# GpSimd forms the low parts of the eleven down projections of a feed-forward part, VectorE those of the gate and up projections

## The chip, the core and the metric

The kernel runs on one core of a Trainium2 chip. A core has TensorE (matrix products), VectorE and ScalarE (work on elements), GpSimd (a programmable engine that can work on elements too), and SyncE, whose queue issues the loads here. Each has its own instruction stream, and they meet only at semaphores. The metric is the device time of one execution in microseconds (us), as the median of several runs.

## What is computed

Two network blocks follow each other on 256 tokens of width 1024, in fp32. The change lies in the last part of the second block, a feed-forward with a short convolution along the tokens (`D_FF` is 2816):

```python
def conv_ffn(h, w_up, conv_w, w_down):
    a, g = jnp.split(dwconv(h @ w_up, conv_w), 2, axis=-1)
    return (jax.nn.silu(g) * a) @ w_down

# second_block, its end
h2 = modulate_2(rmsnorm_2(x, norm2_g[l]), mod[3][:, None], mod[4][:, None])
x = x + mod[5][:, None] * conv_ffn(h2, w_up[l], ffn_conv_w[l], w_down[l])
```

## The kernel before

**Two-part products.** In the feed-forward part each fp32 operand is held as two fp32r tiles: a high part (the value rounded by a copy to fp32r) and a low part (the value minus the high part). A product is three passes, `PASSES = ((0, 0), (0, 1), (1, 0))`: high with high, high with low, low with high. So each weight tile has to be split before TensorE can use it.

**Tiling.** The 2816 hidden columns are taken as 11 pairs of 128 (`FF_PAIRS`). For each pair i there are three weight tiles of 128 x 2048 (1 MB): `ff_a` and `ff_g` (two 128-column slices of `w_up`, 48 matmuls each) and `ff_down` (256 rows of `w_down`, 48 matmuls). These 33 tiles are numbered n = 0 to 32 in the order in which TensorE uses them: a0, g0, a1, g1, d0, a2, g2, d1, and so on to a10, g10, d9, d10. From pair 1 on, tile 3i + 1 is the down tile of pair i - 1. The down products add up over all pairs in four PSUM banks that stay open to the end.

**The way of a weight tile.** SyncE loads it into `ring`, which has 6 slots (line 1240; `reuse` waits for the value in `freed` of the tile 6 places earlier). ScalarE's `high(n)` (line 1687) copies it into the high half of `w_parts[:, n % 3]`, once TensorE is done with tile n - 3, which had that buffer. VectorE's `low(n)` (line 2481) subtracts that high part from the ring tile and writes the low half. It counts up `low_ready`, for which TensorE's `split` waits. The same count frees the ring slot.

**What orders the work.** Each engine's order is written out by hand. `SPLIT_AT[i]` gives the three tiles that ScalarE and VectorE split in pair i: 3i + 2 after the second of the pair's four up results, 3i + 3 after the fourth, and 3i + 4, a down tile, after the hidden values. In pair 0 the first two entries are tiles 3 and 4 (d0), and in pair 10 only tile 32 (d10) is left, as the first. Within a pair VectorE does, for each of the four 128 x 256 up results j, the three taps of the convolution (lines 1723 and 1728, called from 2490 to 2492), and then for q = 0 and 1 the gated product, its high part (line 2502) and its low part (line 1719). These are what `ff_hidden` counts, and the down product of pair i waits for `ff_hidden` 2i + 2. ScalarE takes the up results out of PSUM (line 1286) and forms a tanh (line 1701). TensorE runs a(i), g(i), d(i - 1) (lines 1193 and 1204) and ends with d9 and d10 one behind the other.

**The end.** When the down products are finished, VectorE adds the gated result to x in eight instructions (line 1728), TensorE turns it (line 1226), ScalarE copies it out of PSUM and SyncE stores it. GpSimd has no program of its own: four memsets at the start are all it does.

Of the kernel before, what the change touches and what calls it, by code (L numbers as in the profile page):

```python
# [8 lines left out]
F32 = mybir.dt.float32  # L9
F32R = mybir.dt.float32r  # L10
ALU = mybir.AluOpType
# [16 lines left out]
FF_PAIRS = D_FF // 256  # L28
# [44 lines left out]
RING = 6  # L73
# [94 lines left out]
def build(nc, A, out):  # L168
# [73 lines left out]
    SLOTS = list(plan())  # L242
    MOE_AT = [next(i for i, (what, arg) in enumerate(SLOTS) if what == "moe" and arg[0] == layer) for layer in range(2)]
    freed = {}

    with ExitStack() as ctx:
        def sb(name, shape):
            return ctx.enter_context(nc.sbuf_tensor(name, shape, F32))
# [3 lines left out]
        def sem(name):  # L252
            if name not in sems:
                sems[name] = ctx.enter_context(nc.semaphore(name))
            return sems[name]


        ring = sb("ring", [P, RING, SLOT])
# [28 lines left out]
        with nc.sbuf_tensor("parts", [P, MOE_PARTS], F32R) as parts:  # L287
            h_parts = parts[:, 0:2 * KT * T].rearrange("p (o k t) -> p o k t", o=2, k=KT)
            he_parts = parts[:, 2 * KT * T:(2 * KT + 2 * FT) * T].rearrange("p (o f t) -> p o f t", o=2, f=FT)
            w_parts = parts[:, PARTS - 4 * SLOT:FF_PARTS].rearrange("p (b o n) -> p b o n", b=3, o=2)  # L290
# [128 lines left out]

        SPLIT_AT = [(3, 4, None)] + [(3 * i + 2, 3 * i + 3, 3 * i + 4) for i in range(1, FF_PAIRS)]  # L420
        LOWS = 2 * len(MOE_SPLIT)
        marks = {}


# [36 lines left out]
        block = ctx.enter_context(nc.Block())  # L461
# [3 lines left out]
        def _(pe):  # L465
# [635 lines left out]
            for hd in range(A_H):  # L1101
                for t in range(TT):
                    n = 2 * hd + t
# [72 lines left out]
            def split(what, kt):  # L1176

                g, n = slot[0], len(ff_used)
                assert SLOTS[g][0] == what
                pe.wait_ge(sem("low_ready"), LOWS + n + 1)  # L1180
                freed[g] = (sem("low_ready"), LOWS + n + 1)
                slot[0] += 1
                return [w_parts[:, n % 3, o].rearrange("p (k n) -> p k n", k=kt) for o in range(2)]

            def up(what, first=False):
                w = split(what, KT)
                for m in range(2):
                    ps = to_act.fill(pe)
                    for k in range(KT):
                        if first and m == 0:  # L1190
                            pe.wait_ge(sem("h_split"), k + 1)
                        for i, (a_, b_) in enumerate(PASSES):
                            ins = pe.matmul(ps[:, 0:T], w[a_][:, k, m * P:(m + 1) * P], h_parts[:, b_, k, :],  # L1193
                                            start=k == 0 and i == 0, stop=k == KT - 1 and i == 2)
                    close(to_act, ins)
                ff_used.append((to_act.ready, to_act.n))

            def down(i):
                w = split("ff_down", 2)
                pe.wait_ge(sem("ff_hidden"), 2 * i + 2)  # L1200
                for q in range(2):
                    for m in range(KT):
                        for a_, b_ in PASSES:
                            ins = pe.matmul(banks[4 + m // 2][:, (m % 2) * T:(m % 2 + 1) * T],  # L1204
                                            w[a_][:, q, m * P:(m + 1) * P], f_parts[:, b_, i % 2, q, :], start=False,
                                            stop=i == FF_PAIRS - 1 and q == 1 and a_ == 1, skip_group_check=True)
                        if i == FF_PAIRS - 1 and q == 1 and m % 2:
                            ins.then_inc(sem("ff_done"), 1)
                if i < FF_PAIRS - 1:
                    ins.then_inc(sem("ff_down_used"), 1)  # L1210
                ff_used.append((sem("ff_down_used"), i + 1))
# [61 lines left out]
        def _(act):  # L1273
# [8 lines left out]
            def take(dst, src=None, func=ACT.Identity, n=T, parts=P, done=None, **kw):  # L1282

                ps = tiles.read(act)
                view = ps[0:parts, 0:n] if src is None else src(ps)
                act.activation(dst, view, func, **kw).then_inc(tiles.taken, 1)  # L1286
                tiles.step()
                if done is not None:
                    act.wait_ge(tiles.taken, tiles.n)
# [330 lines left out]
            for hd in range(A_H):  # L1620
                for t in range(TT):
                    n = 2 * hd + t
# [54 lines left out]
            ff0 = len(SLOTS) - 3 * FF_PAIRS  # L1677
# [25 lines left out]
            for t in range(TT):  # L1703
                for half in range(2):
                    take(o_tok[:, t, half * 512:(half + 1) * 512], n=512, done=True)


        @block.vector
        def _(dve):
# [168 lines left out]
            def experts(layer):  # L1878
# [172 lines left out]
                for half in range(2):  # L2051
                    for j in range(4 * half, 4 * half + 4):
                        ps = take()
                        took(dve.tensor_copy(xg[:, 1, j, :], ps))
                    low("gate", 0, 0, half)
                for n in range(12):
                    rank, i = SPLIT_TURNS[n]
                    if n:
                        low("gate", rank, i, 0)
                        low("gate", rank, i, 1)  # L2060
# [302 lines left out]
            for hd in range(A_H):  # L2363
                for t in range(TT):
                    n = 2 * hd + t
# [108 lines left out]
            ff0 = len(SLOTS) - 3 * FF_PAIRS  # L2474

            def low(n):

                if n is None or n >= 3 * FF_PAIRS:
                    return
                dve.wait_ge(sem("high_ready"), LOWS + n + 1)  # L2480
                dve.tensor_tensor(w_parts[:, n % 3, 1, :], ring[:, (ff0 + n) % RING, :],  # L2481
                                  w_parts[:, n % 3, 0, :].bitcast(F32), sub).then_inc(sem("low_ready"), 1)
# [56 lines left out]
```

## Time and profile before

| | |
|---|---|
| median of 3 runs | 1944.4 us (1943.58 to 1946.43) |
| the profiled execution, its own time | 1949.44 us |
| its span, first to last instruction | 1947.6 us |
| TensorE matmul busy | 1828.3 us, 94% of the span |
| VectorE busy | 1056.6 us, 54% |
| ScalarE busy | 733.3 us, 38% |
| GpSimd busy | 0.2 us, 4 instructions |
| line 2481, low parts in the feed-forward part | 33 instructions, 75.4 us |
| line 1687, high parts in the feed-forward part | 33 instructions, 62.8 us |

The profile is of one execution, 5.0 us above the median. Shares over the whole span mix stages with different limits. The feed-forward part is the last stage, about 1743 to 1943 us, and the rows further down are of that stretch. In a timeline row the first number is the start and the second the time covered by the instructions that it merges; in brackets stands the idle time of that engine ahead of them and what ended it. Matmuls are pipelined, so a TensorE row that is busy without a gap shows that nothing held it up. "PEclk" is the share of TensorE's full clock that was granted.

### The profile page before, as it was taken

The page shows a single profiled execution, that of the slowest core. Times are in us where ns is not written, and L with a number is a line of the kernel's source. Part 1 is how long each engine was busy: PE and PEld are TensorE (multiplying, and loading weights), DVE is VectorE, ACT ScalarE, POOL GpSimd, SP SyncE. Part 2 cuts the span into 40 slices and gives each one's busy share as a digit, 9 for nine tenths or more (in the row PEclk, how much of TensorE's full clock was granted, in tenths as well). Part 3 has the DMA queues.
Part 4 walks back from the last instruction along what each step waited for, and adds up shares of the span by engine and source line. Part 5 has one row for each costly group of instructions (what it writes and reads, how often), then busy time and mean ns, then how long its engine had stood idle before and what let it go on. Part 6 is the DMA issues. An engine that isn't in the chain of part 4 may idle for free.

```text
span 1947.6 us, 22802 instructions
## 1 busy us (share of the span) xinstructions
PE 1828.3 (94%) x9181; PEld 1409.1 (72%) x9181; DVE 1056.6 (54%) x1561; ACT 733.3 (38%) x944; POOL 0.2 (0%) x4
## 2 busy tenths in 40 slices
PE   6999999999998989999999989998798899989998
PEld 3786677767777756777677756766445767779998
DVE  1332644447884336544478744037923663438886
ACT  3212433334662415322446640126624333034443
POOL 0000000000000000000000000000000000000000
PEclk9999899998999998999999989999899999989999
DMA  9847666687984696577868902335422222345550
GB/s 360 266 136 260 236 238 259 260 324 259 365 319 136 198 320 258 197 277 285 333 244 333 341 22 87 108 109 194 130 65 65 87 87 87 110 148 176 193 174 23
DMA packets 178593, 392.92 MB, mean 202 GB/s; under 512 B 11317, under 2 KB 102056, under 8 KB 162104
## 3 DMA queue, kind: packets, MB, share of 16 engines
q1 hardware_dynamic: 176814, 389.58, 56.4%
q10 hardware_dynamic: 1674, 1.88, 0.3%
q8 instruction: 73, 1.20, 0.3%
q14 instruction: 32, 0.26, 0.0%
HBM read 390.39 MB, written 1.05 MB: 201 GB/s over the span
## 4 chain that ended last, share of the span: by engine, by line
PE 85%; DVE 8%; ACT 3%; DMA 2%; issue 1%; SPq 0%; DVEq 0%; ACTq 0%
PE bank L493 20%; PE bank L767 18%; PE bank L795 9%; PE bank L1193 7%; PE bank L503 4%; PE bank L598 4%; PE bank L1204 3%; PE bank L779 3%; PE bank L558 3%; DVE work L1728 2%; DMA ring<-in_ada_w_dram 2%; PE bank L1149 2%; PE bank L810 1%; PE bank L515 1%; DVE parts L1978 1%
## 5 line engine op out<-in xcount | busy, mean ns | idle before, releaser
L1978 DVE TENSOR_TENSOR parts<-ring,parts 128x2048 fp32r<-128x2048 f32 x144 | 329.1, 2290 | 168.4 <-ACT parts L1424 167.4
L767 PE MATMUL bank<-parts 128*128 128x512 f32 x1536 | 369.1, 399 | 8.0 <-issue 4.7
L493 PE MATMUL bank<-hh,ring 128*128 128x256 f32 (+1 forms) x1408 | 369.5, 422 | 6.1 <-ACT hh L1329 3.7
L1424 ACT ACTIVATE parts<-ring 128x2048 fp32r<-128x2048 f32 x144 | 275.2, 1917 | 228.6 <-PE bank L767 162.3
L767 PEld LDWEIGHTS bank<-parts 128*128 128x128 f32 x1536 | 292.5, 192 | 77.7 <-issue 17.0
L493 PEld LDWEIGHTS bank<-hh,ring 128*128 128x128 f32 x1408 | 268.6, 192 | 106.4 <-issue 76.4
L1286 ACT ACTIVATE work<-bank 128x256 f32<-128x256 f32 (+3 forms) x223 | 98.3, 445 | 518.2 <-PE bank L493 254.1
L795 PE MATMUL bank<-parts 128*128 128x512 f32 x768 | 179.4, 391 | 3.7 <-DVE parts L2003 3.7
L795 PEld LDWEIGHTS bank<-parts 128*128 128x128 f32 x768 | 143.4, 188 | 36.7 <-DVE parts L2003 4.1
L1193 PE MATMUL bank<-parts 128*128 128x256 f32 x1056 | 131.1, 287 | 7.6 <-DVE parts L2481 7.6
L1193 PEld LDWEIGHTS bank<-parts 128*128 128x128 f32 x1056 | 130.1, 196 | 8.4 <-DVE parts L2481 8.4
L1728 DVE SCALAR_TENSOR_TENSOR work<-work 128x256 f32<-128x256 f32 (+5 forms) x99 | 63.1, 638 | 71.9 <-ACT work L1567 32.6
L598 PE MATMUL bank<-work,ring 128*128 128x256 f32 x384 | 83.6, 380 | 2.5 <-DVE work L1723 1.4
L503 PE MATMUL bank<-ring,hh 128*128 128x256 f32 x384 | 84.4, 380 | 0.0
L598 PEld LDWEIGHTS bank<-work,ring 128*128 128x128 f32 x384 | 72.7, 190 | 13.1 <-DVE work L1723 1.8
L503 PEld LDWEIGHTS bank<-ring,hh 128*128 128x128 f32 x384 | 72.4, 190 | 11.9 <-issue 2.3
L1719 DVE TENSOR_TENSOR work<-work 128x256 f32<-128x256 f32 (+10 forms) x120 | 68.5, 571 | 21.1 <-ACT work L1516 8.3
L2481 DVE TENSOR_TENSOR parts<-ring,parts 128x2048 fp32r<-128x2048 f32 x33 | 75.4, 2291 | 7.4 <-ACT parts L1687 6.9
L1728 DVE SCALAR_TENSOR_TENSOR work<-work,cols 128x256 f32<-128x256 f32 (+1 forms) x144 | 76.2, 529 | 5.1
L1323 ACT ACTIVATE work<-x 128x256 f32<-128x256 f32 x56 | 21.8, 413 | 135.6 <-DVE x L1801 126.9
L1687 ACT ACTIVATE parts<-ring 128x2048 fp32r<-128x2048 f32 x33 | 62.8, 1909 | 23.6 <-PE bank L1204 23.6
L558 PE MATMUL bank<-ring,cond 128*32 128x512 f32 x384 | 52.1, 660 | 13.8 <-DMA ring<-in_ada_w_dram 9.5
(273 smaller groups left out, 1779.9 us busy)
## 6 DMA issues: line engine op xcount, KB each, us to landing
ring<-in_moe_w_gate_dram SPq DMA_DIRECT2D x64, 1024.0 KB, 6.5
ring<-in_moe_w_up_dram SPq DMA_DIRECT2D x64, 1024.0 KB, 7.4
ring<-in_moe_w_down_dram SPq DMA_DIRECT2D x64, 1024.0 KB, 6.8
ring<-in_ada_w_dram SPq DMA_DIRECT2D x48, 1024.0 KB, 7.3
ring<-in_w_in_dram SPq DMA_DIRECT2D x32, 1024.0 KB, 5.9
ring<-in_w_mod_dram SPq DMA_DIRECT2D x24, 1024.0 KB, 5.7
ring<-in_w_up_dram SPq DMA_DIRECT2D x22, 1024.0 KB, 5.1
ring<-in_gla_w_in_dram SPq DMA_DIRECT2D x12, 1024.0 KB, 7.7
```

What stands on the lines that cost most here:

```text
L493: ins = pe.matmul(ps[:, 0:n], w[:, k, m * P:(m + 1) * P], rhs(k), start=k == 0, stop=k == kt - 1)
L503: ins = pe.matmul(ps[:, 0:256], src(k, t), w[:, k, :], start=k == 0, stop=k == KT - 1)
L558: ins = pe.matmul(ps[32 * j:32 * j + 32, :], lhs, w[:, j, :], start=half == 0, stop=half == 1)
L598: ins = pe.matmul(ps[:, 0:T], w[:, k, m * P:(m + 1) * P], rhs(k), start=k == 0, stop=k == KT - 1)
L767: ins = pe.matmul(bank[:, :], xg[:, a_, k, tile * P:(tile + 1) * P], w[b_][:, j, :], start=k == 0 and n == 0, stop=k == KT - 1 and n == 2)
L795: ins = pe.matmul(y_bank(rank, b, n)[:, :], he_t[:, b, a_, q * P:(q + 1) * P], w[b_][:, j, n * 512:(n + 1) * 512], start=i == 0 and q == 0 ...
L1193: ins = pe.matmul(ps[:, 0:T], w[a_][:, k, m * P:(m + 1) * P], h_parts[:, b_, k, :], start=k == 0 and i == 0, stop=k == KT - 1 and i == 2)
L1286: act.activation(dst, view, func, **kw).then_inc(tiles.taken, 1)
L1424: act.activation(moe_w[:, n % 3, 0, :], ring[:, g % RING, :], ACT.Identity)\
L1728: v(dve.scalar_tensor_tensor(out=o, in0=i0, scalar=sc, in1=i1, op0=op0, op1=op1), done)
L1978: dve.tensor_tensor(moe_w[:, n % 3, 1, :], ring[:, (MOE_AT[layer] + AT[key]) % RING, :], moe_w[:, n % 3, 0, :].bitcast(F32), sub).then_inc ...
L2481: dve.tensor_tensor(w_parts[:, n % 3, 1, :], ring[:, (ff0 + n) % RING, :], w_parts[:, n % 3, 0, :].bitcast(F32), sub).then_inc(sem("low_re ...
```

## The change

GpSimd gets a program: for each of the 11 down tiles it waits until ScalarE's high part is there and does the subtraction that line 2481 did, with the same operands, and counts `down_low`. VectorE's `low` skips the down tiles and keeps the 22 of the gate and up projections. TensorE's wait in `split`, and with it the wait that frees the ring slot, goes by `down_low` for a down tile and by `low_ready` with a new count for the others.

```diff
+        FF_KINDS = [what == "ff_down" for what, _ in SLOTS[len(SLOTS) - 3 * FF_PAIRS:]]
+        FF_NTH = [FF_KINDS[:n].count(kind) for n, kind in enumerate(FF_KINDS)]
...
-                pe.wait_ge(sem("low_ready"), LOWS + n + 1)
-                freed[g] = (sem("low_ready"), LOWS + n + 1)
+                low = ((sem("down_low"), FF_NTH[n] + 1) if what == "ff_down" else
+                       (sem("low_ready"), LOWS + FF_NTH[n] + 1))
+                pe.wait_ge(*low)
+                freed[g] = low
...
+        @block.gpsimd
+        def _(pool):
+
+            ff0 = len(SLOTS) - 3 * FF_PAIRS
+            for n in range(3 * FF_PAIRS):
+                if FF_KINDS[n]:
+                    pool.wait_ge(sem("high_ready"), LOWS + n + 1)
+                    pool.tensor_tensor(w_parts[:, n % 3, 1, :], ring[:, (ff0 + n) % RING, :],
+                                       w_parts[:, n % 3, 0, :].bitcast(F32), ALU.subtract).then_inc(sem("down_low"), 1)
...
-                if n is None or n >= 3 * FF_PAIRS:
+                if n is None or n >= 3 * FF_PAIRS or FF_KINDS[n]:
                     return
```

VectorE's order before, from the end of pair 9 into pair 10; line 2481 is the low part, here of d9 and then of d10, with the taps of two up results (lines 1723 and 1728) between them:

```order
L1719 TENSOR_TENSOR parts<-work,parts 128x256 [waits dve_step]
L2481 TENSOR_TENSOR parts<-ring,parts 128x2048 [waits high_ready,ff_hidden]
L1723 TENSOR_SCALAR work<-work,cols 128x256 [waits act_tile_taken]
L1728 SCALAR_TENSOR_TENSOR work<-work,cols 128x256 [waits dve_step] x2
L1723 TENSOR_SCALAR work<-work,cols 128x256 [waits act_tile_taken,ff_conv]
L1728 SCALAR_TENSOR_TENSOR work<-work,cols 128x256 [waits dve_step] x2
L2481 TENSOR_TENSOR parts<-ring,parts 128x2048 [waits high_ready,ff_conv]
```

The same place after the change (line numbers are 15 higher there):

```order
L1734 TENSOR_TENSOR parts<-work,parts 128x256 [waits dve_step]
L1738 TENSOR_SCALAR work<-work,cols 128x256 [waits act_tile_taken,ff_hidden]
L1743 SCALAR_TENSOR_TENSOR work<-work,cols 128x256 [waits dve_step] x2
L1738 TENSOR_SCALAR work<-work,cols 128x256 [waits act_tile_taken,ff_conv]
L1743 SCALAR_TENSOR_TENSOR work<-work,cols 128x256 [waits dve_step] x2
```

Both low parts are gone from VectorE's order, and the taps of pair 10 follow one another. GpSimd's whole order after the change, from the last of its memsets on, holds them with nine others:

```order
L2543 MEMSET const-uint8-127 128x1
L1712 UNCONDITIONAL_BRANCH [waits barrier_Pool_Activation_PE_DVE_SP_gather]
L1719 ISA
L1719 TENSOR_TENSOR parts<-ring,parts 128x2048 [waits high_ready] x11
L246 UNCONDITIONAL_BRANCH
```

The eleven subtractions wait for ScalarE alone, and what stands ahead of them waits for nothing in the feed-forward part.

## Rows read from the trace of the kernel before

**Rows 1.** Busy time in stretches: TensorE, its weight loads, VectorE, ScalarE, GpSimd.
```profile
core 0: us, PE busy (x) PEld busy (x) DVE busy (x) ACT busy (x) POOL busy (x), PEclk, DMA share, GB/s
1768.50:1933.03 164.53, 164.53 (x1374) 164.53 (x1373) 145.97 (x228) 71.83 (x86) 0.00 (x0) 1.00 0.43 144
1812.15:1829.43 17.28, 17.28 (x146) 17.28 (x145) 15.04 (x24) 7.79 (x9) 0.00 (x0) 1.00 0.55 184
```

**Rows 2.** The chain that ended last, its end: start, time, what.
```profile
1916.11 11.52 PE bank L1193 x96
1927.63 11.53 PE bank L1204 x96
...
1939.19 0.49 DVE x L1728
```

**Rows 3.** Timeline of TensorE, one pair: a4 and g4, d3, a5.
```profile
1812.27 11.68 PE L1193 MATMUL bank<-parts 128*128 128x256 f32 x96
1823.79 5.92 PE L1204 MATMUL bank<-parts 128*128 128x256 f32 x48
1829.55 1.72 PE L1193 MATMUL bank<-parts 128*128 128x256 f32 x13
```

**Rows 4.** Timeline of ScalarE: the high part of d3.
```profile
1812.55 1.92 ACT L1687 ACTIVATE parts<-ring 128x2048 fp32r<-128x2048 f32 x1 [2.84 <-PE bank L1204]
```

**Rows 5.** Timeline of VectorE: the low part of d3, and on to that of a5.
```profile
1814.68 2.29 DVE L2481 TENSOR_TENSOR parts<-ring,parts 128x2048 fp32r<-128x2048 f32 x1
1816.89 0.34 DVE L1723 TENSOR_SCALAR work<-work,cols 128x256 f32<-128x256 f32 x1
...
1818.78 0.36 DVE L1723 TENSOR_SCALAR work<-work,cols 128x256 f32<-128x256 f32 x1 [0.51 <-ACT work L1286]
...
1820.58 2.29 DVE L2481 TENSOR_TENSOR parts<-ring,parts 128x2048 fp32r<-128x2048 f32 x1 [0.40 <-ACT parts L1687]
```

**Rows 6.** Groups of VectorE, 1768.50 to 1933.03: busy, mean ns | idle before, releasers.
```profile
L2481 DVE TENSOR_TENSOR parts<-ring,parts 128x2048 fp32r<-128x2048 f32 x28 | 64.2, 2292 | 6.6 <-ACT parts L1687 6.1
L1728 DVE SCALAR_TENSOR_TENSOR work<-work,cols 128x256 f32<-128x256 f32 x80 | 38.8, 485 | 2.8
L1728 DVE SCALAR_TENSOR_TENSOR work<-work 128x256 f32<-128x256 f32 x40 | 16.9, 423 | 1.1
L1723 DVE TENSOR_SCALAR work<-work,cols 128x256 f32<-128x256 f32 x40 | 14.0, 350 | 6.7 <-ACT work L1286 6.4
L1719 DVE TENSOR_TENSOR parts<-work,parts 128x256 fp32r<-128x256 f32 x20 | 8.5, 425 | 0.7
L2502 DVE CAST parts<-work 128x256 fp32r<-128x256 f32 x20 | 5.9, 295 | 0.7
```

**Rows 7.** Timeline: low part of d0, and the last pair on ScalarE, VectorE and TensorE.
```profile
1762.92 2.29 DVE L2481 TENSOR_TENSOR parts<-ring,parts 128x2048 fp32r<-128x2048 f32 x1 [0.41 <-ACT parts L1687]
...
1922.25 1.91 ACT L1687 ACTIVATE parts<-ring 128x2048 fp32r<-128x2048 f32 x1
...
1924.26 2.29 DVE L2481 TENSOR_TENSOR parts<-ring,parts 128x2048 fp32r<-128x2048 f32 x1 [0.40 <-ACT parts L1687]
...
1926.47 0.35 DVE L1723 TENSOR_SCALAR work<-work,cols 128x256 f32<-128x256 f32 x1
...
1927.47 11.68 PE L1204 MATMUL bank<-parts 128*128 128x256 f32 x96
...
1928.22 0.35 DVE L1723 TENSOR_SCALAR work<-work,cols 128x256 f32<-128x256 f32 x1 [0.36 <-ACT work L1286]
...
1932.60 0.43 DVE L1719 TENSOR_TENSOR parts<-work,parts 128x256 fp32r<-128x256 f32 x1
```

**Rows 8.** Timeline: a memset of GpSimd at the start, and the smallest of VectorE.
```profile
0.24 0.10 POOL L2528 MEMSET const-float32-0.0<- 128x1 f32 x1 [0.24 <-issue]
...
1732.35 0.06 DVE L2465 MEMSET work<- 128x4 f32 x1
```

**Rows 9.** Timeline of SyncE: the load of d3, issued when d1's slot came free.
```profile
1784.39 0.37 SPq L1240 DMA_DIRECT2D ring<-in_w_down_dram  x1
```

## Prediction

> **What bounds the kernel now.** I first looked at which engine is never idle in the feed-forward part. In the 164.53 us from the last hidden value of pair 0 to that of pair 10, TensorE is busy for all 164.53 us, at a granted clock of 1.00, which is the upper of its levels, 2.4 GHz; VectorE is busy for 145.97 us and GpSimd not at all [rows 1]. The chain of work that ended last says the same: it runs through TensorE's lines 1193 and 1204 piece by piece to 1939.2 us, and only then over VectorE's last additions [rows 2]. So before the change nothing waits for VectorE here, and work taken from it gains nothing by itself. What can move the time is a new lateness. It needs two margins.
>
> The first is that of a down tile. ScalarE has the high part of d3 at 1812.55 + 1.92 = 1814.47 us [rows 4], VectorE the low part at 1814.68 + 2.29 = 1816.97 us [rows 5], and TensorE takes the tile up at 1823.79 us [rows 3]. The low part may be ready 9.32 us after the high part and is ready after 2.50 us; 6.8 us are spare. A pair of TensorE's work takes 17.28 us [rows 1].
>
> The second is the end. The last hidden value is done at 1932.60 + 0.43 = 1933.03 us. TensorE does d9 and d10 in one piece of 11.68 us from 1927.47 us, of which d9 takes 11.68 - 5.92 = 5.76 us; so d10 starts at 1933.23 us [rows 3, 7]. The spare time there is 0.2 us. Anything that makes VectorE later than it is now at the end moves the end.
>
> **What the change removes.** VectorE loses 11 subtractions. From the start of one to the start of the next instruction is 1816.89 - 1814.68 = 2.21 us [rows 5], so 24 us of VectorE's time go. All of it lay beside TensorE's work, so this is worth 0.
>
> **What it adds.** GpSimd does 11 subtractions of 128 x 2048, each behind ScalarE's high part. The trace has no such instruction on GpSimd. From below the price is VectorE's own, 2.29 us [rows 5]. GpSimd's only rows are memsets of one column, 0.10 us, against 0.06 us for four columns on VectorE [rows 8]; a ratio of 1.7 makes it 3.8 us. If GpSimd fetches its two inputs in turn instead of together, it is two of VectorE's passes, 4.58 us. From above I allow 6 us for the sum and treat more as a rival. I take 4.58 us: the memset's ratio is a floor, since it compares one column with four, and two inputs are what is new. The Trainium skill, GPSIMD Engine Reference, section "Performance versus the Vector engine", measures 4497 ns for an fp32 `tensor_tensor` of N = 2048 against 2293 ns on VectorE; the second agrees with the 2292 ns of [rows 6], the first no row here shows. With that price the sum below would be 12.4 us instead of 13.4 us.
>
> Taken alone, 4.58 us is covered: from 1814.47 us it ends at 1819.1 us, 4.7 us ahead of TensorE. For d10, whose high part is there at 1922.25 + 1.91 = 1924.16 us [rows 7], it ends at 1928.7 us, 4.5 us early.
>
> **What it may take from VectorE.** Here lies the choice. GpSimd's subtraction reads two tiles of SBUF, and VectorE goes on reading SBUF beside it. VectorE's rows tell how much of its access its instructions take. With two inputs, 128 x 256 takes 425 ns and 128 x 2048 takes 2292 ns, that is 1.04 ns a column; with one input 128 x 256 takes 295 ns, and with a column as scalar 350 ns against 485 ns for two inputs [rows 6]. The one-input forms save about 130 ns on 256 columns, half of the time by column, as an engine does that reads one tile through both of the paths that it uses for two. So every VectorE instruction of this stage seems to fill two paths, and a third reader either has a path of its own or takes one of VectorE's. I forecast that it takes one: VectorE stands still while a GpSimd subtraction runs. The Trainium skill, SBUF — State Buffer, section "Who interferes with whom", says this as a rule: the two engines share a pair of ports, VectorE instructions with two SBUF inputs or in a two-port mode contend with a GpSimd instruction that reads SBUF, and whoever comes second waits for the whole of the other. No run so far has both engines at work at once, so the trace neither confirms nor denies it; by that rule the hold is whole, and the time is that of the sum that follows. From the rows alone I hold it for the likelier case by the argument of the two paths, without being able to exclude a path of GpSimd's own.
>
> **The sum with VectorE held.** In the 164.53 us VectorE waits for ScalarE for 6.1 + 6.4 = 12.5 us [rows 6]; those waits can shrink, so its work is 152.0 us. Ten of the subtractions in it go: 152.0 - 10 x 2.21 = 129.9 us. Ten holds come: 129.9 + 10 x 4.58 = 175.7 us, which is 11.2 us more than the 164.53 us that TensorE's work gives it. The eleventh, for d0, stands ahead of this stretch at 1762.92 us, in VectorE's order before the hidden values of pair 0 [rows 7]: 4.58 - 2.21 = 2.4 us more. Together 13.6 us, less the 0.2 us spare at d10: **13.4 us**. Until the lag has eaten the margins TensorE doesn't feel it; after that each pair takes some 0.5 to 1 us longer, and the rest appears at d9 and d10, where no up products lie ahead that TensorE could do meanwhile.
>
> The bounds: the held VectorE fills its time from a price of (164.53 - 129.9)/10 = 3.5 us on. At 2.29 us nothing is added; at 3.8 us it is 3.4 + 1.6 - 0.2 = 4.8 us; at 6 us 25.4 + 3.8 - 0.2 = 29 us. A hold cannot turn into a gain, since TensorE has no wait to lose.
>
> **Edits without a price.** TensorE's waits only change their count. A down tile's ring slot comes free up to some 5 us later; d3's load was issued at 1784.39 us, when d1's slot came free, and its high part begins at 1812.55 us [rows 4, 9], 28 us later. In SyncE's queue the loads behind it wait for later tiles anyway. GpSimd waits for high parts only, has nothing else to do, and its program starts while the first block runs.
>
> **Rivals.** (1) No hold, or a slight one: GpSimd reads beside VectorE, or slows it by less than the 12.5 us of waits can take up. Then d's low part comes 4.7 us early, VectorE is merely freer, TensorE is as full as before, and the time stays: 1944.4 us, from 1943.5 to 1947. For it speaks that TensorE is the bound with 6.8 us spare per down tile; it decides below a held price of about 3.5 us a tile. (2) GpSimd's subtraction takes over 9.32 us, so that TensorE waits for each down tile. At 12 us that is 11 x 2.7 = 29 us with no hold, about 1974 us, and far more with one. The fp32r output is a form of which I have no row on GpSimd; against it stands the memset ratio of 1.7, where four would be needed. (3) Faster by over 3.9 us would need TensorE to have waited for VectorE in this part, and there is no such wait [rows 1].
>
> **How the numbers follow.** The profiled execution has a span of 1947.6 us and a time of 1949.44 us; its sum is 1961.0 us of span. It lies 5.0 us above the median of 1944.4 us, and I carry the difference over to that median: 1944.4 + 13.4 = 1957.8 us. Chances: held 0.55 (1949 to 1973 us for prices of 3.8 to 6 us); no hold or a slight one 0.34; slow GpSimd 0.08; faster 0.03. About 0.2% (3.9 us) is what a measurement of this kernel tells from no change. So faster 0.03, same 0.34, slower 0.63. The two large cases lie on either side of that line, so the range takes both in: 1943 to 1973 us, leaving out the slow GpSimd, the gain and the ends of the held case. The likeliest case's own range is 1949 to 1973 us.
>
> **What would show it.** In the changed kernel's timeline GpSimd should have 11 subtractions of some 4.6 us, or more where they waited for VectorE. The hold is right if VectorE's taps that fall into one of them end late or stand still until it is over, if the taps of pair 10 begin late, if a pair on TensorE takes 17.8 to 18.3 us instead of 17.28 us, and if TensorE shows waits ahead of line 1208 (1204 before), the longest at d9 and d10. If taps run at 485 ns beside GpSimd, the hold is wrong and the time is unchanged. If TensorE waits for line 1719 on GpSimd itself with VectorE idle, GpSimd's price was the mistake. If VectorE has no waits left and TensorE still runs without a gap, the price was under 3.5 us.

## The result, and the profile after

The changed kernel takes 1958.07 us (median of 6 runs, 1955.81 to 1961.6) against 1945.02 us for the kernel before in the same comparison (6 runs): a ratio of 1.0069, with a 95% interval from 1.0056 to 1.0081. That is 13.1 us slower, 11 to 16 us by the interval; forecast were 13.4 us.

First the instructions. These are groups of the feed-forward part of the changed kernel, 1743 to 1955 us: out and in, count | busy us, mean ns | idle before. Lines 1743, 1738, 2517, 1734 and 2496 on VectorE answer to 1728, 1723, 2502, 1719 and 2481 of [rows 6].

```profile
L1208 PE MATMUL bank<-parts 128*128 128x256 f32 x528 | 67.2, 288 | 8.4 <-DVE parts L1734 8.4
...
L1743 DVE SCALAR_TENSOR_TENSOR work<-work 128x256 f32<-128x256 f32 x44 | 61.7, 1403 | 1.9 <-ACT work L1705 0.7
...
L1719 POOL TENSOR_TENSOR parts<-ring,parts 128x2048 fp32r<-128x2048 f32 x11 | 51.0, 4637 | 1879.5 <-ACT parts L1691 1879.5
L2496 DVE TENSOR_TENSOR parts<-ring,parts 128x2048 fp32r<-128x2048 f32 x22 | 50.2, 2292 | 1.0 <-ACT parts L1691 0.4
L1743 DVE SCALAR_TENSOR_TENSOR work<-work,cols 128x256 f32<-128x256 f32 x88 | 42.7, 485 | 3.1
...
L1738 DVE TENSOR_SCALAR work<-work,cols 128x256 f32<-128x256 f32 x44 | 15.5, 352 | 4.9 <-ACT work L1290 3.8
L2517 DVE CAST parts<-work 128x256 fp32r<-128x256 f32 x22 | 10.7, 487 | 0.8
```

GpSimd's eleven subtractions take 4.64 us each. VectorE has 22 instead of 33 subtractions, and yet it waits less than before: 4.9 us ahead of the taps' first instruction (6.7 us in the shorter stretch of [rows 6]). Nearly all of the time went into one group: the SCALAR_TENSOR_TENSOR of the gated product takes 1403 ns on average instead of 423 ns. The CAST goes from 295 to 487 ns on average, by one long instance that is seen below. The taps keep their 485 ns.

A pair shows which ones. The first row is from the chain that ended last (start, time, what), the others are from the timeline.

```profile
1814.54 4.76 DVE work L1743
```

```profile
1814.09 5.20 DVE L1743 SCALAR_TENSOR_TENSOR work<-work 128x256 f32<-128x256 f32 x2
...
1814.38 4.63 POOL L1719 TENSOR_TENSOR parts<-ring,parts 128x2048 fp32r<-128x2048 f32 x1 [13.24 <-ACT parts L1691]
...
1819.32 0.29 DVE L2517 CAST parts<-work 128x256 fp32r<-128x256 f32 x1
...
1821.93 5.99 PE L1208 MATMUL bank<-parts 128*128 128x256 f32 x48 [0.36 <-DVE parts L1734]
...
1831.95 5.20 DVE L1743 SCALAR_TENSOR_TENSOR work<-work 128x256 f32<-128x256 f32 x2
```

GpSimd starts at 1814.38 us and is done at 1819.01 us. The VectorE instruction that comes up meanwhile, at 1814.54 us, needs 0.42 us otherwise; here it lasts 4.76 us and is done at 1819.30 us, 0.29 us after GpSimd. One instruction per subtraction stands still, and the profile counts the standing as busy time of VectorE, not as idle. The same instruction of the next pair starts 1831.95 - 1814.09 = 17.86 us later: VectorE now sets the pace, above the 17.28 us of [rows 1], and the down product waits for its hidden values (line 1734), not for GpSimd's low part.

The end of the stage, timeline:

```profile
1921.57 9.33 POOL L1719 TENSOR_TENSOR parts<-ring,parts 128x2048 fp32r<-128x2048 f32 x2 [13.23 <-ACT parts L1691]
...
1926.52 4.53 DVE L2517 CAST parts<-work 128x256 fp32r<-128x256 f32 x1
...
1933.37 7.49 PE L1208 MATMUL bank<-parts 128*128 128x256 f32 x48 [4.60 <-DVE parts L1734]
...
1941.94 0.42 DVE L1734 TENSOR_TENSOR parts<-work,parts 128x256 fp32r<-128x256 f32 x1
...
1942.51 5.99 PE L1208 MATMUL bank<-parts 128*128 128x256 f32 x48 [1.65 <-DVE parts L1734]
...
1950.64 3.32 PE L1230 MATMUL bank<-con,x 128*128 128x128 f32 x16 [2.14 <-DVE x L1743]
```

GpSimd's last two subtractions run one behind the other and hold two of VectorE's instructions, a gated product and this CAST, between the hidden values of pair 8 and pair 9. TensorE waits 4.60 us ahead of d9 and 1.65 us ahead of d10.

The profiled executions start the stage at different times, so it is best measured from TensorE's first matmul of a0. First two rows of the kernel before, then two of the changed one, the second being the last hidden value of pair 0:

```profile
1746.16 25.95 PE L1193 MATMUL bank<-parts 128*128 128x256 f32 x192 [7.59 <-DVE parts L2481]
...
1941.29 1.97 PE L1226 MATMUL bank<-con,x 128*128 128x128 f32 x16 [2.14 <-DVE x L1728]
```

```profile
1743.60 25.95 PE L1197 MATMUL bank<-parts 128*128 128x256 f32 x192 [7.59 <-DVE parts L2496]
...
1767.77 0.42 DVE L1734 TENSOR_TENSOR parts<-work,parts 128x256 fp32r<-128x256 f32 x1
```

From there the last hidden value is done after 186.9 us before and after 198.8 us now: 11.9 us. Taken to the end of the two spans (1947.6 and 1957.7 us) the lateness is 12.7 us, since in this execution the last transposes also run slower: 3.32 us at a granted clock of 0.56, against 1.97 us at 1.00 before.

### The profile page after: what moved, and what is told of

It is laid out like the page before. It is cut to its first block, busy times and chain, and to the rows that moved or that the text cites. A ratio compares the mean times of both kernels' runs of the same rounds, so it can differ in the third digit from the quotient of the medians.

```text
span 1957.7 us, 22804 instructions
## 1 busy us (share of the span) xinstructions
PE 1827.2 (93%) x9181; PEld 1411.1 (72%) x9181; DVE 1080.0 (55%) x1550; ACT 733.4 (37%) x944; POOL 51.2 (3%) x15
## 4 chain that ended last, share of the span: by engine, by line
PE 76%; DVE 16%; ACT 3%; issue 2%; DMA 2%; SPq 0%; DVEq 0%; ACTq 0%
PE bank L495 19%; PE bank L769 18%; PE bank L797 9%; DVE work L1743 7%; PE bank L505 4%; PE bank L600 4%; PE bank L781 3%; PE bank L560 2%; DMA ring<-in_ada_w_dram 2%; PE bank L1151 2%; PE bank L812 1%; DVE parts L2496 1%; DVE parts L1993 1%; PE bank L517 1%; PE bank L859 1%
## 5 line engine op out<-in xcount | busy, mean ns | idle before, releaser
L1993 DVE TENSOR_TENSOR parts<-ring,parts 128x2048 fp32r<-128x2048 f32 x144 | 329.1, 2291 | 166.5 <-ACT parts L1428 165.5
L1428 ACT ACTIVATE parts<-ring 128x2048 fp32r<-128x2048 f32 x144 | 275.2, 1917 | 230.7 <-PE bank L769 164.4
L769 PEld LDWEIGHTS bank<-parts 128*128 128x128 f32 x1536 | 292.8, 193 | 79.3 <-issue 18.6
L797 PEld LDWEIGHTS bank<-parts 128*128 128x128 f32 x768 | 143.4, 188 | 36.7 <-DVE parts L2018 4.1
L1743 DVE SCALAR_TENSOR_TENSOR work<-work 128x256 f32<-128x256 f32 (+5 forms) x99 | 106.3, 1073 | 72.6 <-ACT work L1571 32.6
L1197 PE MATMUL bank<-parts 128*128 128x256 f32 x1056 | 131.1, 287 | 7.6 <-DVE parts L2496 7.6
L1197 PEld LDWEIGHTS bank<-parts 128*128 128x128 f32 x1056 | 130.1, 196 | 8.4 <-DVE parts L2496 8.4
L1719 POOL TENSOR_TENSOR parts<-ring,parts 128x2048 fp32r<-128x2048 f32 x11 | 51.0, 4637 | 1879.5 <-ACT parts L1691 1879.5
L505 PEld LDWEIGHTS bank<-ring,hh 128*128 128x128 f32 x384 | 72.4, 190 | 11.9 <-issue 2.3
L1208 PE MATMUL bank<-parts 128*128 128x256 f32 x528 | 67.2, 288 | 8.4 <-DVE parts L1734 8.4
L1208 PEld LDWEIGHTS bank<-parts 128*128 128x128 f32 x528 | 65.5, 196 | 10.0 <-issue 9.8
```

The lines of the kernel that those rows point to most:

```text
L505: ins = pe.matmul(ps[:, 0:256], src(k, t), w[:, k, :], start=k == 0, stop=k == KT - 1)
L769: ins = pe.matmul(bank[:, :], xg[:, a_, k, tile * P:(tile + 1) * P], w[b_][:, j, :], start=k == 0 and n == 0, stop=k == KT - 1 and n == 2)
L797: ins = pe.matmul(y_bank(rank, b, n)[:, :], he_t[:, b, a_, q * P:(q + 1) * P], w[b_][:, j, n * 512:(n + 1) * 512], start=i == 0 and q == 0 ...
L1428: act.activation(moe_w[:, n % 3, 0, :], ring[:, g % RING, :], ACT.Identity)\
L1743: v(dve.scalar_tensor_tensor(out=o, in0=i0, scalar=sc, in1=i1, op0=op0, op1=op1), done)
L1993: dve.tensor_tensor(moe_w[:, n % 3, 1, :], ring[:, (MOE_AT[layer] + AT[key]) % RING, :], moe_w[:, n % 3, 0, :].bitcast(F32), sub).then_inc ...
```

## The experiments

The theory, "hold": VectorE stands still while a GpSimd instruction runs that it started behind. Its rivals: "late tile" (GpSimd hands the low parts over too late), "order" (the new order on VectorE or the new waits cost something by themselves).

**The relief without GpSimd.** The low parts of the down tiles are left out:

```diff
-                low = ((sem("down_low"), FF_NTH[n] + 1) if what == "ff_down" else
+                low = ((sem("high_ready"), LOWS + n + 1) if what == "ff_down" else
...
-        @block.gpsimd
...
```

> The changed kernel without GpSimd's subtractions: the low parts of the eleven down tiles are left out, TensorE waits for their high parts and multiplies with what an earlier tile left there. VectorE has the relief, and nobody pays for it. Theory 'hold': nothing stands in VectorE's way and TensorE was the bound: 1945 us, within 0.2%, a pair of 17.28 us. Rival 'order' (the new order on VectorE or the new counts that TensorE waits for cost something by themselves): slower by some of the 13 us. Rival 'VectorE was a bound': faster by more than 4 us.

Measured: 1944.73 us against 1945.54 us, ratio 0.9988 (0.9977 to 0.9999). Eleven subtractions fewer on VectorE are worth 0.1%, if anything. VectorE's relief turns into idle time, as its group of taps shows (34.4 us of idle, nearly all behind ScalarE):

```profile
L1727 DVE TENSOR_SCALAR work<-work,cols 128x256 f32<-128x256 f32 x44 | 15.5, 352 | 34.4 <-ACT work L1290 34.3
```

"Order" falls: the same order on VectorE, with TensorE waiting for the high parts of the down tiles instead of for GpSimd, costs nothing.

**GpSimd's work without its result.** The kernel before, and beside it eleven subtractions that nobody waits for:

```diff
+        @block.gpsimd
+        def _(pool):
+            for n in range(4, 3 * FF_PAIRS):
+                if n == 32 or n % 3 == 1:
...
+                    pool.wait_ge(sem("high_ready"), LOWS + n + 1)
+                    pool.tensor_tensor(f_sq[:, :, :], hh[:, 0:4, :].rearrange("p k (h t) -> p (k h) t", h=2),
+                                       hh[:, 4:8, :].rearrange("p k (h t) -> p (k h) t", h=2), ALU.subtract).then_inc(sem("down_low"), 1)
```

> The kernel before, with VectorE forming all 33 low parts, and beside them 11 subtractions of 128x2048 on GpSimd that nobody waits for: they read two halves of a tile that is not in use any more, write a scratch tile, and start with the down tiles' high parts. Nothing that TensorE needs comes from GpSimd. Theory 'hold' (VectorE stands still while GpSimd subtracts, net 4.34 us each as in the changed kernel's rows: 4.76 us for an instruction that takes 0.42 us otherwise): VectorE's work in the stretch after pair 0 is 152.0 + 10 x 4.34 = 195.4 us against 164.5 us, and 4.3 us for the first: 35 us slower, about 1980 us, and a pair on TensorE of about 20 us. Rival 'late tile' (the change was slow because GpSimd hands over the down tiles' low parts later than VectorE did): no change, 1945 us.

Measured: 1984.11 us against 1945.54 us, ratio 1.0198 (1.0181 to 1.0215), 38.6 us slower. "Late tile" falls: nothing that TensorE needs came from GpSimd. VectorE's gated product, timeline:

```profile
1818.03 5.27 DVE L1740 SCALAR_TENSOR_TENSOR work<-work 128x256 f32<-128x256 f32 x2
...
1838.16 5.28 DVE L1740 SCALAR_TENSOR_TENSOR work<-work 128x256 f32<-128x256 f32 x2
```

The tiles that the subtractions read and write are needed by nobody then, and VectorE's instructions wait for none of them; they are held all the same. A pair takes 20.13 us. With the hold of 5.27 - 0.88 = 4.4 us taken off, 15.7 us are VectorE's own work with three subtractions; the changed kernel's 17.86 us are the same less one of them (2.21 us), with a hold of 4.3 us. One number for the hold explains both. The whole came out 3.6 us above the 35 us that were expected. Timeline of TensorE, three of its eleven down products, the last one being d10:

```profile
1828.18 7.50 PE L1204 MATMUL bank<-parts 128*128 128x256 f32 x48 [2.60 <-DVE parts L2493]
...
1908.72 6.01 PE L1204 MATMUL bank<-parts 128*128 128x256 f32 x48 [2.60 <-DVE parts L2493]
...
1964.52 7.49 PE L1204 MATMUL bank<-parts 128*128 128x256 f32 x48 [2.98 <-DVE parts L1731]
```

From a0's first matmul, at 1740.82 us, d10 starts 223.7 us in, against 187.1 us before: 36.6 us are lag. Another 1.6 us are d10 itself, whose 48 matmuls take 7.49 us, at a granted clock of 0.77, instead of 5.92 us.

**Half of each tile.** GpSimd subtracts columns 0 to 1023 of a down tile, VectorE the rest:

```diff
-                    pool.tensor_tensor(w_parts[:, n % 3, 1, :], ring[:, (ff0 + n) % RING, :],
-                                       w_parts[:, n % 3, 0, :].bitcast(F32), ALU.subtract).then_inc(sem("down_low"), 1)
+                    pool.tensor_tensor(w_parts[:, n % 3, 1, 0:1024], ring[:, (ff0 + n) % RING, 0:1024],
+                                       w_parts[:, n % 3, 0, 0:1024].bitcast(F32), ALU.subtract).then_inc(sem("down_low"), 1)
...
+                if FF_KINDS[n]:
+                    dve.tensor_tensor(w_parts[:, n % 3, 1, 1024:2048], ring[:, (ff0 + n) % RING, 1024:2048],
+                                      w_parts[:, n % 3, 0, 1024:2048].bitcast(F32), sub).then_inc(sem("low_half"), 1)
+                    return
```

> GpSimd forms columns 0 to 1023 of each down tile's low part, VectorE columns 1024 to 2047. Theory 'hold', with a hold in proportion to the length: net 2.1 us and 1.15 us of its own per tile instead of 2.21 us, so VectorE's work after pair 0 is 152.0 - 22.1 + 32.5 = 162.4 us, just under the 164.5 us of TensorE: no wait in the pairs, 1 to 2 us at the end, 1945 to 1948 us. If a hold had a fixed price, whatever the length: 13 us slower or more. If each hand-over between the two engines cost something: more than the changed kernel, over 1958 us.

Measured: 1946.48 us against 1945.54 us, ratio 1.0006 (0.9993 to 1.0019): no difference. GpSimd's instruction takes 2.40 us in most pairs, the held one 2.65 us instead of 0.43 us, and VectorE has just enough room. So the hold goes by the length of the GpSimd instruction, and a hold of this size costs nothing that the measurement shows.

```profile
1810.39 2.40 POOL L1723 TENSOR_TENSOR parts<-ring,parts 128x1024 fp32r<-128x1024 f32 x1 [14.82 <-ACT parts L1695]
```

```profile
1810.43 2.65 DVE L1738 TENSOR_TENSOR parts<-work,parts 128x256 fp32r<-128x256 f32 x1
```

**Four pieces.** The changed kernel with GpSimd's subtraction in four:

```diff
+                    for q in range(0, SLOT, 512):
-                    pool.tensor_tensor(w_parts[:, n % 3, 1, :], ring[:, (ff0 + n) % RING, :],
+                        pool.tensor_tensor(w_parts[:, n % 3, 1, q:q + 512], ring[:, (ff0 + n) % RING, q:q + 512],
...
```

> The changed kernel with each GpSimd subtraction in four pieces of 128x512. Theory 'hold by instruction' (the second to come waits for the whole of the other's instruction): a held VectorE instruction now lasts at most some 1.6 us instead of 4.76 us, VectorE gets in between two pieces, the sum of the holds stays, 4.3 us or a little more per tile: 1956 to 1963 us. If the two only shared a rate, VectorE's instructions would have been stretched evenly in the changed kernel and would be so here, with the same time. If VectorE came first whenever both want it, GpSimd's pieces would be stretched and the time would go back towards 1945 us.

Measured: 1953.45 us against 1945.54 us, ratio 1.0039 (1.0025 to 1.0054): 7.9 us slower, less than the 11 us that were the least expected. VectorE and GpSimd in one pair, timeline:

```profile
1811.41 1.87 DVE L1745 SCALAR_TENSOR_TENSOR work<-work 128x256 f32<-128x256 f32 x2
1813.32 1.27 DVE L2519 CAST parts<-work 128x256 fp32r<-128x256 f32 x1
1814.62 1.40 DVE L1736 TENSOR_TENSOR parts<-work,parts 128x256 fp32r<-128x256 f32 x1
1816.06 1.87 DVE L1745 SCALAR_TENSOR_TENSOR work<-work 128x256 f32<-128x256 f32 x2
1817.96 0.29 DVE L2519 CAST parts<-work 128x256 fp32r<-128x256 f32 x1
...
1828.88 1.87 DVE L1745 SCALAR_TENSOR_TENSOR work<-work 128x256 f32<-128x256 f32 x2
```

```profile
1811.71 5.48 POOL L1720 TENSOR_TENSOR parts<-ring,parts 128x512 fp32r<-128x512 f32 x4 [11.99 <-ACT parts L1691]
```

The first of the four pieces by itself:

```profile
1811.71 1.29 POOL L1720 TENSOR_TENSOR parts<-ring,parts 128x512 fp32r<-128x512 f32 x1 [11.99 <-ACT parts L1691]
```

The two take turns, instruction by instruction: four VectorE instructions are held for about 1 us each, and GpSimd's four pieces take 5.48 us instead of 4.63 us. About half of these 0.85 us is the price of four instructions in place of one: the first piece takes 1.29 us, and four times that is 5.2 us. The rest seems to be waiting: behind held VectorE instructions a piece takes up to 1.48 us, so GpSimd waits too. What the expectation missed is that the holds get smaller. The pair takes 1828.88 - 1811.41 = 17.47 us. Less the 13.5 us that VectorE's own work takes in a pair of the changed kernel (17.86 - 4.34 us), some 4.0 us of them are hold, instead of 4.3 us. That GpSimd now bears part of the waiting is a reading that fits, and no run tests it alone. The pair is only 0.2 us above TensorE's 17.28 us, and the lag at the end is smaller.

**One input, and none.** As the eleven extra subtractions, but as a copy and as a memset of 128x2048:

```diff
-                    pool.tensor_tensor(f_sq[:, :, :], ...
+                    pool.tensor_copy(f_sq[:, :, :], hh[:, 0:4, :].rearrange("p k (h t) -> p (k h) t", h=2)).then_inc(sem("down_low"), 1)
```

```diff
-                    pool.tensor_tensor(f_sq[:, :, :], ...
+                    pool.memset(f_sq[:, :, :], 0.0).then_inc(sem("down_low"), 1)
```

> As e1_extra_subtractions, but each GpSimd instruction has one input: it copies 128x2048 to the scratch tile. VectorE forms all 33 low parts and nobody waits for GpSimd. Its length is not known; half of the subtraction's 4.63 us would be 2.3 us. Theory 'hold' with any GpSimd instruction that reads: net 2.0 us each gives 152.0 + 20 = 172.0 us against 164.5 us and 2 us for the first, 9 us slower, about 1954 us. If only a GpSimd instruction with two inputs holds VectorE: 1945 us.

> As e1_extra_subtractions, but each GpSimd instruction only writes: it sets 128x2048 of the scratch tile to zero. If the two engines meet in reading alone: VectorE's instructions keep their lengths, 1945 us. If they meet in writing too, instructions of VectorE are held in it: with a length of about 2 us, 8 us slower; which forms are held (one input: TENSOR_SCALAR and CAST, two inputs: SCALAR_TENSOR_TENSOR and TENSOR_TENSOR) tells what they share.

Measured: the copy 1952.15 us against 1944.66 us, ratio 1.0032 (1.0019 to 1.0046); the memset 1948.95 us against the same, ratio 1.0024 (1.0014 to 1.0033). By the medians that is 7.5 us and 4.3 us slower, where 9 us and 8 us were expected for lengths of 2.3 us and 2 us. Groups with the copy:

```profile
L1739 DVE SCALAR_TENSOR_TENSOR work<-work 128x256 f32<-128x256 f32 x44 | 33.4, 760 | 1.2
L1716 POOL COPY work<-hh 128x2048 f32<-128x2048 f32 x11 | 21.0, 1906 | 1900.9 <-ACT parts L1687 1900.9
...
L2513 DVE CAST parts<-work 128x256 fp32r<-128x256 f32 x22 | 6.5, 295 | 0.8
```

And with the memset:

```profile
L1716 POOL MEMSET work<- 128x2048 f32 x11 | 19.9, 1808 | 1897.2 <-ACT parts L1687 1897.2
L2513 DVE CAST parts<-work 128x256 fp32r<-128x256 f32 x22 | 19.2, 871 | 0.8
L1739 DVE SCALAR_TENSOR_TENSOR work<-work 128x256 f32<-128x256 f32 x44 | 18.6, 424 | 1.2
L1734 DVE TENSOR_SCALAR work<-work,cols 128x256 f32<-128x256 f32 x44 | 17.0, 386 | 4.6 <-ACT work L1286 3.8
```

One memset that fell on instructions of both kinds, timeline of GpSimd and of VectorE:

```profile
1771.53 1.81 POOL L1716 MEMSET work<- 128x2048 f32 x1 [15.34 <-ACT parts L1687]
```

```profile
1771.87 0.89 DVE L1739 SCALAR_TENSOR_TENSOR work<-work 128x256 f32<-128x256 f32 x2
1772.79 0.70 DVE L2513 CAST parts<-work 128x256 fp32r<-128x256 f32 x1
```

GpSimd takes 1.91 us for one input and 1.81 us for none, against 4.63 us for two. The copy holds the two-input instruction that comes up behind it (760 ns on average instead of 423 ns). The memset, which reads nothing, leaves the two-input forms alone, and holds the one-input forms: CAST takes 871 ns on average instead of 295 ns, TENSOR_SCALAR 386 ns instead of 350 ns. The means of the two-input forms, 424 ns as ever, would not show this by themselves, for in most pairs the instruction that came up during the memset was a CAST. The memset at 1771.53 us shows it: two gated products start and end during it at their usual length, and the CAST behind them is held until it is over. So VectorE's second input meets GpSimd's reads, and what meets GpSimd's writes is the fast one-input forms. The Trainium skill, SBUF — State Buffer, section "Who interferes with whom", gives the rule: a two-input instruction contends with a GpSimd instruction that reads, not with one that only writes, and a two-port mode, which cast and tensor_scalar can enter, contends with GpSimd. These rows agree as far as they go. No one-input form came up during a copy, so a copy against those is not shown.

**The last two tiles back on VectorE.** GpSimd keeps d0 to d8:

```diff
-        FF_KINDS = [what == "ff_down" for what, _ in SLOTS[len(SLOTS) - 3 * FF_PAIRS:]]
+        FF_KINDS = [what == "ff_down" and n < 31 for n, (what, _) in enumerate(SLOTS[len(SLOTS) - 3 * FF_PAIRS:])]
...
-                low = ((sem("down_low"), FF_NTH[n] + 1) if what == "ff_down" else
+                low = ((sem("down_low"), FF_NTH[n] + 1) if FF_KINDS[n] else
```

> The changed kernel with d9 and d10, the last two down tiles, back on VectorE; GpSimd keeps d0 to d8. Theory 'hold': VectorE's work after pair 0 is 152.0 - 8 x 2.21 + 8 x 4.34 = 169.0 us against 164.5 us, 4.5 us, and 2.1 us for d0, less 0.2 us: 6.4 us slower, 1951 us; pairs of 17.87 us as in the changed kernel, but no two holds in a row between the last hidden values, so the 4.60 us wait ahead of d9 is nearly gone. If the change's 13 us came from anything outside the eleven instructions: still 1957 us.

Measured: 1954.87 us against 1944.66 us, ratio 1.0043 (1.0028 to 1.0059), and 1955.37 us against 1945.14 us in a second comparison: 10.2 us slower instead of 6.4 us. The wait ahead of d9 is gone, but there is one ahead of d10 (timeline of TensorE):

```profile
1926.81 5.92 PE L1208 MATMUL bank<-parts 128*128 128x256 f32 x48
1936.55 8.54 PE L1208 MATMUL bank<-parts 128*128 128x256 f32 x48 [3.81 <-DVE parts L1734]
```

The same 48 matmuls take 5.92 us in d9 and 8.54 us in d10. The stretches of the two (busy times of TensorE, its loads, VectorE, ScalarE, GpSimd, then the granted clock):

```profile
1926.81:1932.73 5.92, 5.92 (x50) 5.72 (x48) 5.63 (x10) 0.80 (x2) 0.00 (x0) 1.00 0.00 0
1936.55:1945.09 8.54, 8.54 (x48) 8.34 (x48) 1.92 (x4) 0.00 (x0) 0.00 (x0) 0.66 0.01 2
```

**The wait filled.** To see whether standing idle was what lowered the clock, the same kernel with 30 matmuls that nobody reads:

```diff
+            pe.wait_ge(to_act.taken, to_act.n)
+            for _ in range(30):
+                pe.matmul(banks[0][:, 0:T], w_parts[:, 0, 0, 0:P], h_parts[:, 0, 0, :], start=True, stop=True)
             down(FF_PAIRS - 1)
```

> e7_last_two_on_vector with 30 matmuls of 128x256 put between d9 and d10 on TensorE, where it stood idle for 3.81 us waiting for VectorE; they go into a PSUM bank that is free then, and nobody reads them. At 0.12 us each they last 3.6 us and end before VectorE is done. In e7 d10's 48 matmuls took 8.54 us at a mean granted clock of 0.66, where d10 takes 5.92 us at 1.00 in the kernel before. Theory 'the clock fell because TensorE stood idle': d10 takes 5.9 to 6.0 us at 1.00, and the time falls by 2.6 us against e7, to about 1952 us, although work is added. If d10 was slow for another reason (its operands, the hold): it stays at 8.5 us and the time at 1955 us.

> e7_last_two_on_vector once more, on the same chip as e10_filled_wait, for comparison: 1955 us, d10 slow after TensorE's wait.

Measured on the same chip: 1953.2 us (1952.94 to 1954.14) against 1955.37 us (1954.31 to 1955.46) without the filling, 2.2 us faster with more work. Timeline of TensorE:

```profile
1932.86 3.76 PE L1224 MATMUL bank<-parts 128*128 128x256 f32 x30
1936.84 5.99 PE L1208 MATMUL bank<-parts 128*128 128x256 f32 x48 [0.22 <-DVE parts L1737]
```

d10 takes 5.99 us, at a granted clock of 1.00. The wait for VectorE thus cost twice: the time itself, and a lower clock behind it.

**Where the stage does wait for VectorE.** At the start of the part TensorE stands idle for 7.59 us until VectorE has a0's low part. The kernel before with a0 split ahead of the normalization, in time that ScalarE and VectorE spend waiting:

```diff
             squares(lambda k: f_sq[:, k, 0:T], residual_in(2))
+            high(0)
             inverse(D)
...
-            for n in range(3):
+            for n in range(1, 3):
                 high(n)
...
             v(dve.memset(f_zero, 0.0), sem("f_zeros"))
+            low(0)
             norm(gains[:, 5, :])
```

(`low` is shortened in the same way, and both functions stand further up.)

> The kernel before with one place moved, on the engines that it has: the first weight tile of the feed-forward part (a0) is split ahead of the normalization, where ScalarE and VectorE wait for it, instead of behind the eight high and eight low parts of the normalized input. In the rows of before VectorE's low part of a0 stands from 1743.82 us, behind those, and TensorE starts at 1746.16 us; the first of the input's low parts is there at 1741.2 us. If that low part is what TensorE waits for: some 4 to 5 us faster, 1940 us. If TensorE is then held by the input's parts one by one, or by the next tile g0, less than 2 us.

Measured: 1939.62 us (1938.79 to 1940.72) against 1944.66 us, ratio 0.9972 (0.996 to 0.9983): 5.0 us faster, and faster than both kernels. VectorE's low part and TensorE's start, timeline:

```profile
1729.52 2.29 DVE L2476 TENSOR_TENSOR parts<-ring,parts 128x2048 fp32r<-128x2048 f32 x1 [1.43 <-ACT parts L1679]
...
1736.77 13.49 PE L1193 MATMUL bank<-parts 128*128 128x256 f32 x98 [3.30 <-DVE parts L2483]
```

TensorE's idle time falls from 7.59 to 3.30 us, and the 192 matmuls behind it take 24.77 us instead of 25.95 us, at a granted clock of 0.93 instead of 0.88.

## Why the prediction was right

**What bounds the part.** TensorE, with nothing to gain from VectorE's relief: shown by the run without GpSimd (ratio 0.9988). This holds from the last hidden value of pair 0 on, where [rows 1] begin. The rival of a gain was set aside because TensorE has no wait for VectorE in this part, and that was too broad: at the start there is one of 7.59 us, for a0's low part. The change does not touch it (7.59 us before and after), so the forecast did not suffer.

**The price of a subtraction.** 4.58 us were taken, as two of VectorE's passes; measured 4.63 us. That the two inputs are fetched in turn, the reason given, is not shown: a copy with one input takes 1.91 us, so the second input and the subtraction together add 2.7 us, more than a whole copy. The fp32r output, which the prediction had no row for, costs nothing: with fp32 output the eleven extra subtractions take 4.63 us too. The Trainium skill, GPSIMD Engine Reference, section "Performance versus the Vector engine", had 4497 ns; the rows here are 3% above.

**The hold.** This was the choice on which the forecast stood, and it held: each subtraction stops one instruction, ten times a gated product (4.6 to 4.8 us instead of 0.42 us) and once a CAST (4.53 us instead of 0.29 us). So the engines do not meet at semaphores alone: VectorE waits for GpSimd here where no semaphore ties them. The sign that was named for it was off. Taps were to end late, and they keep their 485 ns, because no tap came up during a subtraction; the gated product did. The argument from rows, that every VectorE instruction fills two paths by which it reads, is borne out for the two-input forms: the copy holds them, the memset does not. For the one-input forms it is not. What is shown to hold those is a memset, which reads nothing, so they meet GpSimd in writing; whether its reading would hold them too stays open.

**The sum.** From the last hidden value of pair 0 to that of pair 10 the forecast was 129.9 us of work and 10 x 4.58 us of hold, 175.7 us. Measured are 174.2 us (1768.19 to 1942.36 us). The hold that VectorE feels is 4.34 us, not 4.58 us, since VectorE's instruction ahead runs into GpSimd's first tenths and the held one is done 0.29 us behind it; that takes off 2.4 us. VectorE's own work came to 174.2 - 43.4 = 130.8 us, 0.9 us more than the sum had. The lateness ahead of that stretch, where d0's hold lies, was 2.25 us of the 2.4 us forecast. So the lateness of the last hidden value is 11.9 us where 13.6 us were forecast.

**Partly chance.** In the profiled execution the slower transposes at the end add some 0.8 us, which the forecast had not. They are not shown to belong to the change. The same 16 matmuls are nearly as slow in the run with a0 split early, where GpSimd does no work, and fast with nine tiles on GpSimd:

```profile
1930.71 3.04 PE L1226 MATMUL bank<-con,x 128*128 128x128 f32 x16 [2.14 <-DVE x L1729]
```

```profile
1947.24 1.97 PE L1230 MATMUL bank<-con,x 128*128 128x128 f32 x16 [2.15 <-DVE x L1743]
```

The agreement of 13.4 us with the measured 13.1 us is thus partly chance: by the rows the last hidden value is 11.9 us late, 1.7 us less than forecast, and that is inside the measured interval of 11 to 16 us too. What makes up the rest to 13.1 us stays open.

**Where TensorE waits.** Forecast for a pair were 17.8 to 18.3 us; it is 17.86 us. The longest wait is ahead of d9, as forecast, and larger there than the bare lag because two subtractions come one behind the other.

**The rivals.** The range of 1943 to 1973 us took in the case of no hold as well, so that the time lies in it does not decide between the two; the 11 to 16 us and the rows do. No hold: its row would have been gated products of 423 ns beside GpSimd, and ten of them take 4.6 to 4.8 us. Slow GpSimd: 4.63 us is half of the 9.32 us that a down tile allows, and TensorE waits for line 1734, not 1719. The threshold was put at a hold of about 3.5 us; half a tile, with its 2.2 us of hold and 1.2 us of VectorE's own, costs nothing, which fits, and the four pieces, with 4.0 us, cost 0.2 us per pair.

**What the same sum missed.** Applied to nine tiles it gave 6.4 us and the chip said 10.2 us. Of the difference 2.6 us are d10 at the lower clock, shown by filling the wait. Measured from a0's first matmul, d10 starts 194.8 us in instead of the 187.1 us before, so 7.7 us are lag, 1.3 us more than the sum. 0.9 us of that may be the work by which the sum was short in the changed kernel too; 0.4 us stay open.

## What to carry to other kernels

Before work is moved from VectorE to GpSimd, count it as if it stayed, and longer: while GpSimd subtracts one tile from another, VectorE comes to a halt at its next instruction, so here a subtraction of 2.21 us that goes is replaced by a hold of 4.3 us. By that it could pay only where VectorE would be waiting anyway, which no run here tried. Four short pieces cost less than one long instruction (7.9 us against 13.1 us). Ask first whether the stage waits for VectorE at all; where it does, at the start of this one, moving one tile's split into idle time gained 5 us without a further engine.

## What the runs showed of the hardware that was not expected

- **The profile books a hold as busy time.** VectorE's busy time rose from 1056.6 to 1080.0 us over the span although it has eleven instructions fewer. A mean of 1403 ns in a group where 423 ns is usual is the sign; no wait is listed.
- **GpSimd's length goes by more than the columns.** 128x2048 fp32 took 1.81 us with no input (a memset), 1.91 us with one (a copy) and 4.63 us with two (a subtraction); VectorE's subtraction takes 2.29 us.
- **A wait of TensorE can cost its clock too.** After 4.60 us of waiting ahead of d9 the next 48 matmuls took 7.49 us in the changed kernel (granted clock 0.77), after 3.81 us ahead of d10 8.54 us with nine tiles on GpSimd (granted clock 0.66 on the mean, between the levels of 1.2 and 2.4 GHz), and 5.99 us where matmuls that nobody reads had filled that wait. Not every wait did it: with the eleven extra subtractions, 48 matmuls took 7.50 us behind one wait of 2.60 us and 6.01 us behind another. What tells these apart was not tried.
